# A gated linear attention reordered between the projections and the neighbourhood attention

## The diff under test

The edit does seven things.

1. The scans of the decay (bcum) and all exponents that follow from them are computed by DVE before k is rotated and before the q tile is evacuated; before, the first k rotation, the q tile and the v tile came ahead of them.
2. The decayed k (zl) is multiplied and transposed by PE right after the v tile, ahead of the last v tile; before, this came in step 2 of the main loop.
3. The exponents of the sub-blocks on the k side are no longer made by DVE: where DVE made four subtractions and a minimum over a block (kk_args) and ACT one exponential over 128x1024, ACT now makes 16 exponentials of 128x64 for a block, straight from bcum with a scale and a bias per row (the new tile refs).
4. The limit is taken after the exponential, as a minimum with exp(40), in the multiplication by k or q that follows.
5. The exponentials of blocks 0 and 1 are made ahead of the main loop; block j from 2 on in step j, after the scores of block j-2.
6. State products come in step 1 in place of 3, scores of block j in step 2+j in place of 4+j, outputs in step 3+j in place of 5+j.
7. In the first layer, the products for the gate rows (PAIR_STEP) move from steps 0, 0, 1, 1, 4, 4 to 2, 2, 3, 3, 4, 5.

```diff
 LIMIT = 40.0
+LARGEST = math.exp(LIMIT)
 TAU = 16.0
...
-PAIR_STEP = (0, 0, 1, 1, 4, 4, 5, 6, 7, 8, 9, 10)
+PAIR_STEP = (2, 2, 3, 3, 4, 5, 5, 6, 7, 8, 9, 10)
 TURN_STEP = (4, 7, 11)
...
 def gla_scores_at(step):
-    return [j for j in range(NP) if step == 4 + j]
+    return [j for j in range(NP) if step == 2 + j]
 def gla_outs_at(step):
-    return [j for j in range(NP) if step == 5 + j]
+    return [j for j in range(NP) if step == 3 + j]
...
 FILLS = {
-    "S": ["a1", "c1", "n1", "zf", "rk", "va0", "kdf", "ufa"] + [("sc", j) for j in range(NP)]
+    "S": ["a1", "c1", "n1", "zf", "rk", "kdf", "va0", "ufa"] + [("sc", j) for j in range(NP)]
     + ["n2"],
-    "P": ["a2", "c2", "n1", "zf", "rk", "va0", "g1_0", "kdp", "ufb", "g2_0", "g1_1", "g2_1", "g1_2", "g2_2", "n2"],
-    "O": ["b1", "zb", "rq", "va1", "kdb", "uba"] + [("go", j) for j in range(NP)]
+    "P": ["a2", "c2", "n1", "zf", "rk", "kdp", "va0", "ufb", "g1_0", "g2_0", "g1_1", "g2_1", "g1_2", "g2_2", "n2"],
+    "O": ["b1", "zb", "kdb", "rq", "va1", "uba"] + [("go", j) for j in range(NP)]
     + [("pv", c, u) for c in range(PAIRS) for u in range(UNITS)],
     "X": ["b2", "zb", "rq", "va1", "ubb"] + [f for g in range(STEPS) for f in x_fills_at(g)],
...
-                shifted(T_Q, by_stream(kq[:, 1, :])).then_inc(row_made, 1)
-                act.wait_ge(v_out, 1 + 16 * 4 * l)
-                high(T_V1B)
-                shifted(T_V, by_stream(vT[:])).then_inc(row_made, 1)
-
-                high(T_PAIR)
                 for i, buf in enumerate((zl, z)):
                     for d in range(2):
-                        act.wait_ge(args_made, l * 2 + d + 1)
+                        act.wait_ge(args_made, l * 4 + 2 * i + d + 1)
                         act.activation(buf[:, d, :], buf[:, d, :], ACT.Exp, scale=1.0 / TAU).then_inc(exps_made, 1)
+                    if i == 0:
+                        shifted(T_Q, by_stream(kq[:, 1, :])).then_inc(row_made, 1)
                 for d, end in ((0, CHUNK - 1), (1, 0)):
                     act.activation(decay[:, d, :], bcum[:, d, end:T:CHUNK], ACT.Exp, scale=1.0 / TAU).then_inc(exps_made, 1)
+                high(T_V1B)
+                act.wait_ge(v_out, 1 + 16 * 4 * l)
+                shifted(T_V, by_stream(vT[:])).then_inc(row_made, 1)
+                high(T_PAIR)
+                act.wait_ge(rope_made, l + 1)
+                for d in range(2):
+                    act.activation(kq[:, d, :], bcum[:, d, :], ACT.Exp, scale=1.0 / TAU).then_inc(exps_made, 1)
                 high(T_PAIR + 1)
                 act.wait_ge(full["P"], after("P", "va0", l))
                 shifted(T_V1B, by_stream(vT[:])).then_inc(row_made, 1)
-                act.wait_ge(rope_made, l + 1)
-                for d in range(2):
-                    act.activation(kq[:, d, :], bcum[:, d, :], ACT.Exp, scale=1.0 / TAU).then_inc(exps_made, 1)
-
+
+                def kk_exps(j):
+
+                    act.wait_ge(refs_made, l + 1)
+                    if j >= 2:
+                        act.wait_ge(full["S"], after("S", ("sc", j - 2), l))
+                    for d in range(2):
+                        for ch in range(2):
+                            for i in range(4):
+                                n = (j * P + ch * CHUNK) // SUB + i
+                                t0 = j * P + ch * CHUNK
+                                ins = act.activation(kk[:, j % 2, d, ch, i, :], bcum[:, d, t0:t0 + CHUNK], ACT.Exp,
+                                                     bias=refs[:, d, n:n + 1], scale=-1.0 / TAU)
+                    ins.then_inc(kk_exp, 1)
...
-                if l == 0:
-                    move_products(0)
+                kk_exps(0)
+                q_by_head(0)
+                kk_exps(1)
                 for g in range(STEPS):
                     for j in range(NP):
-                        if g == (3 + j if j else 0):
-                            act.wait_ge(kk_arg, l * NP + j + 1)
-                            act.activation(kk[:, j % 2], kk[:, j % 2], ACT.Exp, scale=1.0 / TAU).then_inc(kk_exp, 1)
-                        if g == (4 + j if j else 0):
+                        if j and g == 1 + j:
                             q_by_head(j)
+                    for j in range(2, NP):
...
-                    dve.wait_ge(late_in, 16 * NLATE)
-                link(rotate(0, T_K, "S", "P", "rk", kr))
-                evacuate(T_Q, 32 ** -0.5)
-                low(T_V1A)
...
+                for d in range(2):
+                    whole = bcum[:, d, :].rearrange("p (n s) -> p n s", s=CHUNK)
+                    end = (CHUNK - 1, 0)[d]
+                    dve.tensor_tensor(zl[:, d, :].rearrange("p (n s) -> p n s", s=CHUNK),
+                                      wide(bcum[:, d, end:T:CHUNK], CHUNK), whole, ALU.subtract).then_inc(args_made, 1)
+                for d in range(2):
+                    sub = bcum[:, d, :].rearrange("p (n s) -> p n s", s=SUB)
+                    dve.tensor_tensor(z[:, d, :].rearrange("p (n s) -> p n s", s=SUB), sub,
+                                      wide(bcum[:, d, SUB // 2:T:SUB], SUB), ALU.subtract).then_inc(args_made, 1)
+                dve.tensor_scalar(refs[:], bcum[:, :, SUB // 2:T:SUB], 1.0 / TAU, None, ALU.mult).then_inc(refs_made, 1)
+                if l == 0:
+                    dve.wait_ge(late_in, 16 * NLATE)
+                link(rotate(0, T_K, "S", "P", "rk", kr))
+                for d in range(2):
+                    dve.wait_ge(exps_made, l * 8 + d + 1)
+                    dve.tensor_tensor(zl[:, d, :], zl[:, d, :], kr[:], ALU.mult).then_inc(kd_made, 1)
+                evacuate(T_Q, 32 ** -0.5)
+                low(T_V1A)
                 evacuate(T_V)
                 low(T_V1B)
-                for d in range(2):
-                    end = (CHUNK - 1, 0)[d]
-                    sub = bcum[:, d, :].rearrange("p (n s) -> p n s", s=SUB)
-                    whole = bcum[:, d, :].rearrange("p (n s) -> p n s", s=CHUNK)
-                    link(dve.tensor_tensor(z[:, d, :].rearrange("p (n s) -> p n s", s=SUB), sub,
-                                           wide(bcum[:, d, SUB // 2:T:SUB], SUB), ALU.subtract))
-                    dve.tensor_scalar(z[:, d, :], z[:, d, :], LIMIT * TAU, None, ALU.min)
-                    dve.tensor_tensor(zl[:, d, :].rearrange("p (n s) -> p n s", s=CHUNK),
-                                      wide(bcum[:, d, end:T:CHUNK], CHUNK), whole, ALU.subtract).then_inc(args_made, 1)
-                for b, n, cols in (("S", 4, slice(0, 4)), ("P", 1, slice(4, 5))):
-                    take(b, "va0")
-                    dve.tensor_copy(v_la[:, cols, 0:P], bank[b][:, 0:n * P].rearrange("p (n f) -> p n f", f=P)
-                                    ).then_inc(free[b], 1)
-                rotate(1, T_Q, "O", "X", "rq", qr).then_inc(rope_made, 1)
-                dve.wait_ge(rope_made, l + 1)
-                evacuate(T_V1B)
-                low(T_PAIR)
-                low(T_PAIR + 1)
-                for i, (buf, fac, made) in enumerate(((zl, kr, kd_made), (z, qr, qe_made))):
-                    for d in range(2):
-                        dve.wait_ge(exps_made, l * 8 + 2 * i + d + 1)
-                        dve.tensor_tensor(buf[:, d, :], buf[:, d, :], fac[:], ALU.mult).then_inc(made, 1)
-                for b, n, cols in (("O", 4, slice(0, 4)), ("X", 1, slice(4, 5))):
-                    take(b, "va1")
-                    dve.tensor_copy(v_la[:, cols, P:2 * P], bank[b][:, 0:n * P].rearrange("p (n f) -> p n f", f=P)
-                                    ).then_inc(free[b], 1)
-                for d in range(2):
-                    dve.wait_ge(exps_made, l * 8 + 6 + d + 1)
-                    dve.tensor_tensor(kq[:, d, :], kq[:, d, :], qr[:], ALU.mult).then_inc(qi_made, 1)
                 take("S", "kdf")
                 dve.tensor_copy(kdT[:, 0, 0:4, :], S[:].rearrange("p (n f) -> p n f", f=P)).then_inc(free["S"], 1)
                 take("P", "kdp")
                 dve.tensor_copy(kdT[:, :, 4, :], PT[:, 0:2 * P].rearrange("p (d f) -> p d f", f=P)).then_inc(free["P"], 1)
                 take("O", "kdb")
                 dve.tensor_copy(kdT[:, 1, 0:4, :], O[:].rearrange("p (n f) -> p n f", f=P)).then_inc(free["O"], 1)
-                def kk_args(j):
-
-                    for d in range(2):
-                        b = bcum[:, d, j * P:(j + 1) * P]
-                        ref = b[:, SUB // 2:P:SUB].rearrange("p (c i) -> p c i", c=2)
-                        for ch in range(2):
-                            ins = dve.tensor_tensor(
-                                kk[:, j % 2, d, ch], wide(ref[:, ch, :], CHUNK),
-                                b[:, ch * CHUNK:(ch + 1) * CHUNK].unsqueeze(1).broadcast_to([P, 4, CHUNK]), ALU.subtract)
-                    link(ins)
-                    dve.tensor_scalar(kk[:, j % 2], kk[:, j % 2], LIMIT * TAU, None, ALU.min).then_inc(kk_arg, 1)
+                link(rotate(1, T_Q, "O", "X", "rq", qr))
...
```

(142 more changed lines are left out.)

## What the kernel has to compute

```python
la = log_sigmoid(lr @ w_gate + b_gate) / GLA_GATE_TAU        # per token and key channel, forward and backward
# gla_chunk_scan: q, k, v, la cut into chunks of 64 tokens; b = cumulative sum of la within the chunk
o_inter = (q * exp(b)) @ S                                   # from the state
attn    = sum_d q[t] * k[s] * exp(b[t] - b[s])  (s <= t)     # within the chunk
o_intra = attn @ v
S       = exp(b_last) * S + (k * exp(b_last - b))^T @ v      # state for the next chunk
# the layer
q, k    = axial rotary(q, k)                                 # latent tokens
y_la    = rms_norm(o_fwd + o_bwd) * silu(g)
x = x + gate1 * (concat(y_pool, y_na, y_la) @ w_out)
x = x + gate2 * swiglu(rms_norm(x) * (1 + scale2) + shift2)
```

## The kernel as it stood

| | before |
|---|---|
| time, median of 3 runs | 1726.16 us (1725.52 to 1728.94) |
| profiled execution, its own time | 1726.34 us |
| span of its profile | 1724.6 us |
| PE busy (matmuls) | 1649.1 us, 96% of the span |
| DVE busy | 1047.6 us, 61% |
| ACT busy | 574.4 us, 33% |
| POOL busy | 428.9 us, 25% |
| mean granted clock of PE | 0.984 of full speed |

### Profiler output for the unedited kernel

How to read it: one execution, slowest core, us unless ns; L and a number is a source line. 1 busy time by engine, 2 the same in 40 slices (tenths; PEclk the granted TensorE clock), 3 DMA queues, 4 the chain that set the end, 5 groups by cost and what they waited for, 6 DMA issues and landing times. The chain is left out here.

```text
span 1724.6 us, 29309 instructions
## 1 busy us (share of the span) xinstructions
PE 1649.1 (96%) x12104; PEld 1586.1 (92%) x12104; DVE 1047.6 (61%) x1940; ACT 574.4 (33%) x950; POOL 428.9 (25%) x177
## 2 busy tenths in 40 slices
PE   4979999999999999999998799999999999999998
PEld 4867889899999999999998688988999999999998
DVE  4467666767887488528786856575877613431332
ACT  4224455354222122212343445544432212221221
POOL 1000000025333433333450000000644333333332
PEclk9899999999999999999999999999999999999999
DMA  9234322112444344334331011221223322222223
GB/s 363 79 135 161 107 68 68 54 50 98 147 146 135 110 146 147 102 101 150 108 120 61 27 46 59 69 72 37 84 92 114 101 74 73 73 74 73 73 64 107
DMA packets 51308, 171.04 MB, mean 99 GB/s; under 512 B 6352, under 2 KB 9232, under 8 KB 51088
## 3 DMA queue, kind: packets, MB, share of 16 engines
q1 hardware_dynamic: 51216, 169.81, 29.9%
HBM read 165.98 MB, written 3.80 MB: 98 GB/s over the span
## 5 line engine op out<-in xcount | busy, mean ns | idle before, releaser
L534 POOL TENSOR_TENSOR w_lo<-w_raw,w_hi 128x1024 fp32r<-128x1024 f32 (+1 forms) x152 | 394.6, 2596 | 1279.5 <-ACT w_hi L597 1244.3
L597 ACT ACTIVATE w_hi<-w_raw 128x1024 fp32r<-128x1024 f32 (+2 forms) x194 | 200.1, 1032 | 664.1 <-PE acc L1362 609.1
L1362 PE MATMUL acc<-h_lo,w_hi 128*128 128x320 f32 (+1 forms) x1456 | 335.5, 312 | 0.0
L1362 PE MATMUL acc<-h_hi,w_hi 128*128 128x320 f32 (+1 forms) x1456 | 335.3, 312 | 0.0
L1362 PEld LDWEIGHTS acc<-h_hi,w_hi 128*128 128x128 f32 x1456 | 246.7, 190 | 1.6 <-issue 1.3
L1362 PEld LDWEIGHTS acc<-h_lo,w_hi 128*128 128x128 f32 x1456 | 246.5, 190 | 0.0
L1362 PE MATMUL acc<-h_hi,w_lo 128*128 128x320 f32 (+1 forms) x1456 | 230.3, 310 | 0.0
L1362 PEld LDWEIGHTS acc<-h_hi,w_lo 128*128 128x128 f32 x1456 | 219.7, 189 | 0.0
L1220 DVE SCALAR_TENSOR_TENSOR x<-acc,mods,x 128x320 f32<-128x320 f32 (+2 forms) x192 | 72.6, 434 | 221.9 <-PE acc L1362 200.9
L1362 PE MATMUL acc<-y_lo,w_hi 128*128 128x320 f32 x808 | 184.0, 309 | 0.0
L1362 PE MATMUL acc<-y_hi,w_hi 128*128 128x320 f32 x808 | 184.0, 309 | 0.0
(11 more groups left out here) (246 smaller groups left out, 2125.0 us busy)
## 6 DMA issues: line engine op xcount, KB each, us to landing
w_raw<-in_w SPq DMA_DIRECT2D x176, 512.0 KB, 3.5
mod_w<-in_w_ada SPq DMA_DIRECT2D x56, 512.0 KB, 4.5
w_gm<-in_w_ada SPq DMA_DIRECT2D x24, 512.0 KB, 4.6
bias<-in_bias SPq DMA_DIRECT2D x16, 576.0 KB, 4.8
w_ada<-in_w_ada SPq DMA_DIRECT2D x16, 512.0 KB, 14.2
w_raw<-in_w SPq DMA_DIRECT2D x16, 384.0 KB, 3.1
x<-in_x SPq DMA_DIRECT2D x4, 640.0 KB, 10.1
out_x<-x SPq DMA_DIRECT2D x8, 320.0 KB, 3.9
```

The costliest lines, as they stand in the source:

```text
L534: pool.tensor_tensor(w_lo[p][:, 0:n], raw[p][:, 0:n], w_hi[p][:, 0:n].bitcast(F32), ALU.subtract).then_inc(lo_made[p], 1)
L597: act.activation(w_hi[p][:, 0:n], raw[p][:, 0:n], ACT.Copy).then_inc(hi_made[p], 1)
L1362: mm = pe.matmul(acc[p][:, half, 0:m.shape[-1]], w[:, k * P:(k + 1) * P], m, start=w is w_hi[p] and k == 0 and part is hi, stop=w is w_lo[ ...
```

## Expected

PE was taken to bound the kernel nearly everywhere, with idle time where the change acts. About 10 us back in the second layer and 3 us in the first gave 1726 - 13 = 1713 us, range 1703 to 1721 us.

## Measured

About level: a run takes 0.28% less time than it did.

Over 20 runs the changed kernel took 1720.98 us median (1717.55 to 1725.36); the kernel before took 1726.01 us beside it. The ratio is 0.9972 with a 95% interval of 0.9963 to 0.9982, so the kernel became faster by about 5 us (3 to 6). The forecast was 13 us and 1713 us: the sign was right, the size was less than half. The time itself lies at the slow end of the range that was given (1703 to 1721 us).

What follows compares the result with a forecast made beforehand.

Steps and rivals of the forecast that it cites:

- What bounds the kernel: Whole kernel: PE bounds it nearly everywhere, but idles 17.4 us in the second layer's changed part and 9.2 in the first's.
- The relief of DVE: Attention loop over blocks: the change takes 1.43 + 0.70 us of DVE out of each block, 10.7 us a layer.
- The step that failed: Gated attentions: PE gets back about 10 of 17.4 idle us in the second layer and 3 us in the first.
- The earlier transposes of the decayed k: Main loop: transposes and state products come two steps earlier, so the chain starts sooner and more tile matmuls fill time.
- The cost of the exponentials: ACT, each block: 0.2 us per 64-column exponential, 3.2 us for 16, about 2.1 us more than the one replaced.
- The other side: ACT's queue: exponentials at twice the estimate delay splits and evacuations; both layers lose about 3 us, near 1732; slower: 0.04.
- The first layer's gate products: First layer: a wait for the moved gate products eats some of the gain, leaving 3 us there.
- Nothing downstream would swallow it: After 1005 us: PE is busy without gaps, so nothing there should swallow the 13 us gain.

## Afterwards

### Why the prediction was right in sign and wrong in size

**The main cause.** The reordering took waits of PE out of the gated attentions (6.9 us for the queries by head, q_heads, which ACT makes, in the second layer among them), but put two new ones into PE's path that ate most of that. The rotation of q waited 4.9 us in the second and 2.1 us in the first layer for a PSUM bank that the decayed k now used first. And the mask of an early block stood in DVE's program behind the low part of a weight tile, whose high part stood on ACT behind 16 exponentials of a later block; this held PE for 5.8 and 4.4 us. Both gated attentions together fell only from 223.9 to 221.4 us. Giving q the bank first took 7.0 us off the changed kernel (1713.98 us), doing ACT's tile work (the high part of the next weights, the shift, the square) ahead of the exponentials took off 11.7 us (1709.26 us), and both together 19.7 us (1701.29 us, a ratio of 0.9853 to the kernel before). Not all of these gains is waiting undone: PE's granted clock moved with the edits too, both ways.

**What bounds the kernel: right.** The forecast said that PE bounds the kernel but idles in the gated attentions, and that the gain would be had there. With both orders put right, it was: the two attentions took 202.4 us in place of 223.9. The relief of DVE was right in size too: 10.7 us a layer were forecast, and over the projections and the attention's loop behind them DVE's busy time fell by 10.8 us in the first and 10.9 us in the second layer.

**The step that failed:** that PE would get back about 10 us of the second layer's idle time and 3 us of the first layer's. The gated attention of the second layer became 0.7 us shorter and that of the first 1.8 us, and PE's idle time in them fell by 2.4 us in the second layer (19.9 to 17.5) and 1.6 us in the first (15.6 to 13.9). The forecast counted what left DVE and checked that ACT had enough free time in sum (it called ACT free for more than half of the stretch in which the attention's loop runs); it did not follow the new order through the engines' programs, and so put the two new waits at nothing. The idle time was there to be had: with q given the bank first and ACT's tile work ahead of its exponentials, PE's idle time was 10.9 and 7.1 us, 9.0 and 8.4 us less than before. The longest of the new waits shows how a delay is passed on to what stands behind it, needed or not. The chain was: exponentials for block 4 on ACT, the high weight part behind them, DVE's low part waiting for it for 4.93 us, the ready mask of block 2 behind that, bank S, PE. ACT's high part starts at 973.25 us, as the exponentials end. On the order within an engine the Trainium skill says in "TensorE: Matmul & The Clock Gate", section "Architectural detail: the array is 16× 32×32, not 1× 128×128": "ACT/DVE are strict FIFO". The trace agrees: none of the later instructions of ACT and DVE in this chain started ahead of the one in front of it.

**The earlier transposes of the decayed k: right in place, wrong in price.** The forecast took it as free that they come sooner, and read them only as a start that moves ahead. It did not look at the order of the fills in bank O, where they now came ahead of the rotation of q: that price was 4.9 and 2.1 us of PE's time.

**The cost of the exponentials: too low.** The forecast worked out 0.2 us each and 3.2 us for 16 from exponentials of 10 and 640 columns, which had no bias per row. Measured were 0.33 us each, and 3.91 us for 16, which overlap. The Trainium skill, "ScalarE: Activation LUTs", section "What ACT_TABLE_LOAD costs", gives 280 ns plus 0.833 ns per column for an activation with a bias per row, with about 93 ns of overlap between neighbours; for 64 columns that is an estimate of 333 ns, and about 3.9 us for 16. The trace agrees. But 0.7 us a block is not the main miss: with the same 16 exponentials, only their place behind ACT's tile work took 11.7 us off; and in the changed kernel's order, with the exponents back on DVE, the kernel took 1719.52 us, about as the changed one.

**The other side, as it was named, came in part.** It was written that tile splits and evacuations would queue behind the 16 small exponentials if they cost twice the estimate of 3.2 us, and that the kernel would then end near 1732 us. They queued at 1.2 times the estimate, and the kernel still gained 5 us; at the same cost they no longer held PE as long once their place on ACT was changed (5.8 us fell to 2.0, 4.4 to 0.6).

**The first layer's gate products: wrong in sign.** A wait for the moved products was expected to eat some gain. PE's waits for their weights (3.7 us before) fell to 1.7 us, and a wait of 2.8 us of the products' transposes for the states went away; a wait of 2.3 us of the first scores for the states is new there.

**Nothing downstream would swallow it: right for the second layer** (710.9 us before and 711.4 after the first score). Between the layers the kernel gained 2.8 us that was not forecast, by a stretch of half clock near 335 us that is missing in two traces of the changed kernel. Its cause stays open. Without this difference of the clock the gain in the trace would have been 2.7 us in place of 5.5, so that half of what was gained did not come by the mechanism of the forecast.

### What to carry to other kernels

When work moves from a busy engine to an idle one, compare not only sums: write down what stands behind the moved work in the new engine's program, and who waits for that; work that is needed late belongs behind work that is needed soon. When a step moves ahead, go through the fills of its PSUM bank in order, for the bank's next user now waits for the copy out of it, and so for all that stands ahead of that copy. A releaser in the profile is the last link: the engine that it names had itself waited 4.93 us for another one here.

### What the runs showed of the hardware

An exponential of 128x64 with a scale and a bias per row takes 331 to 340 ns on ACT, and 16 that follow each other take 3.91 to 3.92 us, so they start about 239 ns apart; two of 128x10 without a bias per row took 0.31 us together.

PE's granted clock moves time to places that an edit does not touch. With q ahead of the decayed k in its PSUM bank, the unchanged loop of the second layer took 69.3 us at a mean clock of 0.86, where it had taken 65.8 us at 0.92, and that of the first layer 76.9 us at 0.98 in place of 80.9 us at 0.94; with ACT's tile work ahead of its exponentials the stretch between the layers went from 723.1 to 726.1 us. Two traces of the changed kernel agree within 0.3 us in every stretch of the table, but its 20 runs spread from 1717.55 to 1725.36 us, with mean granted clocks from 0.978 to 0.986. A difference of 3 us in a trace of this kernel can be the clock's, and a stretch is to be compared with its granted clock beside it.
